# A two-layer transformer trunk with 32 experts: the per-layer-input product moved behind the last group's gate products, the router's weight sums taken later, fewer filler matmuls

### Which function is being tuned?

```python
for i in range(DEPTH):
    mix = dsa_attention(h, w_in_a[i], w_o_a[i], slopes)    # layer 1: moba_attention with shared k, v
    h = layer_norm(ALPHA * h + mix, ln_g[i, 0], ln_b[i, 0])
    ffn = hier_moe(h, w_router_group[i], b_router_group[i], w_router_expert[i],
                   b_router_expert[i], w_gate[i], w_up[i], w_down[i])
    # an expert: (silu(x @ w_gate[e]) * (x @ w_up[e])) @ w_down[e]; w_gate, w_up 1024x512, w_down 512x1024
    h = layer_norm(ALPHA * h + ffn, ln_g[i, 1], ln_b[i, 1])
    ple = (p[i] @ w_ple[i]) * jax.nn.sigmoid(h @ w_ple_gate[i])   # p 256x256, w_ple 256x1024, w_ple_gate 1024x1024
    h = layer_norm(ALPHA * h + ple, ln_g[i, 2], ln_b[i, 2])
```

### What was edited?

The PLE product leaves the place behind the last group and is taken inside it, after the last group's gate products and ahead of the turning of its weights and its up products, into banks 0, 1, 6 and 7; the last group's scatter, its two turnings and the gate's banks move to other banks. `w_ple` leaves the ring: its 1 MB goes into the buffer of `hT`, which nobody reads during the expert stage, by a load issued ahead of the loads of the seventh group. (A branch for more than 32 rows an expert takes the product again.) The ring's order shifts by one slot. The setup sums over the router's weights are taken after the index projection's third product instead of before it, into bank 7; the loads of `p` get their own semaphore and are issued after the first load of key and value weights. In the router the logit products go between the turnings, half a block at a time, and of the fillers there one of two is left at the second place and none at the third; the filler pair ahead of the last quarter of down products is gone.

```diff
--- before.py
+++ after.py
...
@@ -230,17 +230,18 @@
 
         dense = [cols(w_in_a[0], IQ0, IDXW), cols(w_in_a[0], K0, 2 * KV), cols(w_in_a[0], Q0, 512),
                  cols(w_in_a[0], Q0 + 512, 512), cols(w_o_a[0], 0, 512), cols(w_o_a[0], 512, 512),
-                 (w_ple[0].rearrange("(k p) n -> p k n", p=P), PC, D), cols(w_pg[0], 0, 512),
-                 cols(w_pg[0], 512, 512), cols(w_kv, 0, 2 * KV), cols(w_q_b[0], 0, 512),
+                 cols(w_pg[0], 0, 512), cols(w_pg[0], 512, 512), cols(w_kv, 0, 2 * KV), cols(w_q_b[0], 0, 512),
                  cols(w_q_b[0], 512, 512), cols(w_o_b[0], 0, 512), cols(w_o_b[0], 512, 512),
-                 (w_ple[1].rearrange("(k p) n -> p k n", p=P), PC, D), cols(w_pg[1], 0, 512),
-                 cols(w_pg[1], 512, 512)]
+                 cols(w_pg[1], 0, 512), cols(w_pg[1], 512, 512)]
         A_IDX = 0
-        W_KV, W_Q, W_O, W_PLE = (1, 9), (2, 10), (4, 12), (6, 14)
+        W_KV, W_Q, W_O, W_PG = (1, 8), (2, 9), (4, 11), (6, 13)
         K_BANK = (6, 4)
-        BEFORE = (6, 14, len(dense))
-        TURN = BEFORE[0] % SLOTS
-        assert all(n % SLOTS == TURN for n in BEFORE[:DEPTH]) and len(dense) - BEFORE[1] <= SLOTS
+        PLE_BANK = (0, 1, 6, 7)
+        BEFORE = (6, 13, len(dense))
+        for S_ in main + more:
+            S_.turn = BEFORE[layer_of[S_]] % SLOTS
+        assert len(dense) - BEFORE[1] <= SLOTS and (NGRP * GCH) % SLOTS == 0
...
+        def comb_bank(place, k):
+
+            return k + 2 if place is LAST else k
+
+        def wturn_bank(place):
+
+            return bank[4 if place is LAST else 7]
+
+        def mturn_bank(place):
+
+            return bank[2 if place is LAST else 6]
...
             sp.dma_start(wr[:, :, :, :], w_router).then_inc(small_in, 16)
             sp.dma_start(brow[0:1, :, :], b_router).then_inc(small_in, 16)
             sp.dma_start(cols_ln[:, :, :, :], ln_cols).then_inc(small_in, 16)
+            load_dense(W_KV[0])
             for layer in range(DEPTH):
-                sp.dma_start(psb[:, layer, :, :], p[layer, 0, :, :].rearrange("(b p) c -> p b c", p=P)).then_inc(small_in, 16)
-            for j in range(W_KV[0], BEFORE[0]):
+                sp.dma_start(psb[:, layer, :, :], p[layer, 0, :, :].rearrange("(b p) c -> p b c", p=P)).then_inc(p_in, 16)
+            for j in range(W_Q[0], BEFORE[0]):
                 load_dense(j)
             for layer in range(DEPTH):
                 S, M = main[layer], more[layer]
                 for c in range(SLOTS):
 
                     j = BEFORE[layer] + c - SLOTS
-                    if j >= 0:
+                    if layer and j < BEFORE[layer - 1]:
+                        sp.wait_ge(main[layer - 1].used, NGRP * GCH - (BEFORE[layer - 1] - j - 1))
+                    elif j >= 0:
                         sp.wait_ge(dense_used, j + 1)
                     load_expert(S, layer, 0, c, FIRST if c < GCH else MIDDLE)
                 for c in range(SLOTS, NGRP * GCH):
+                    if c == (NGRP - 2) * GCH:
+                        sp.wait_ge(router_dot, TB * layer + TB)
+                        sp.dma_start(ple_w, w_ple[layer].rearrange("(k p) n -> p k n", p=P)).then_inc(small_in, 16)
                     sp.wait_ge(S.used, c - SLOTS + 1)
                     load_expert(S, layer, 0, c, FIRST if c < GCH else LAST if c >= (NGRP - 1) * GCH else MIDDLE)
...
@@ -927,7 +952,7 @@
             for layer in range(DEPTH):
                 attention(layer, attn[layer])
                 router(layer)
-                passes(dve, layer, expert_group, next_round)
+                passes(dve, layer, expert_group, next_round, ple_again)
                 for b in range(TB):
                     if b:
                         for j in range(2):
@@ -940,11 +965,8 @@
                     for j in range(2):
                         m = 2 * b + j
                         dve.wait_ge(gate_sig, 4 * layer + m + 1)
-                        if m < 3:
-                            dve.wait_ge(ple_dot, 3 * layer + m + 1)
-                        else:
-                            dve.wait_ge(dense_used, W_PLE[layer] + 1)
-                        link(V.tensor_tensor(gated[:, m, :], bank[m][:, :], gate[:, m, :], ALU.mult))
+                        dve.wait_ge(ple_dot, 4 * layer + m + 1)
+                        link(V.tensor_tensor(gated[:, m, :], bank[PLE_BANK[m]][:, :], gate[:, m, :], ALU.mult))
                         dve.wait_ge(rows_ready, 4 * (3 * layer + 1) + m + 1)
                         link(V.scalar_tensor_tensor(acc[:, b, j * 512:(j + 1) * 512], acc[:, b, j * 512:(j + 1) * 512],
                                                     ALPHA, gated[:, m, :], ALU.mult, ALU.add))
@@ -977,9 +999,9 @@
                                         h[:, b, (4 * j + k) * P:(4 * j + k + 1) * P], ident[:, :])
                     ins.then_inc(turned, 1)
 
-            def turn_sums(layer, b):
-
-                for j in range(2):
+            def turn_sums(layer, b, *halves):
+
+                for j in halves:
                     pe.wait_ge(mixed, 4 * layer + 2 * b + j + 1)
                     for k in range(4):
                         ins = transpose(bank[2 * b + j][:, k * P:(k + 1) * P],
@@ -1011,18 +1033,17 @@
                 w = dense_slot(A_IDX)
                 for n in range(2):
                     columns(bank[4][:, n * T:(n + 1) * T], w, n * P, P)
+                columns(bank[5][0:IDX_DIM + IDX_HEADS, 0:T], w, IK0 - IQ0, IDX_DIM + IDX_HEADS).then_inc(dense_used, 1)
                 pe.wait_ge(consts_ready, 7)
-                mm(bank[6][:, 0:DEPTH * 2 * (NG + NE)], ones[:, :], logit_sums.rearrange("p l i n -> p (l i n)"),
+                mm(bank[7][:, 0:DEPTH * 2 * (NG + NE)], ones[:, :], logit_sums.rearrange("p l i n -> p (l i n)"),
                    start=True, stop=True).then_inc(setup_dot, 1)
-
-                columns(bank[5][0:IDX_DIM + IDX_HEADS, 0:T], w, IK0 - IQ0, IDX_DIM + IDX_HEADS).then_inc(dense_used, 1)
 
...
             def turn_p():
-                pe.wait_ge(small_in, SMALL_LOADS)
                 pe.wait_ge(idx_copied, 5)
+                pe.wait_ge(p_in, 16 * DEPTH)
...
@@ -1046,7 +1067,6 @@
                     for b in range(TB):
                         turned_here(event, b)
                     index_projections()
-                    pe.wait_ge(consts_ready, 10)
...
                     elif layer == 0:
                         index_products()
+                        pe.wait_ge(consts_ready, 10)
+                    if layer and b == 0:
+                        pe.wait_ge(gate_sig, 4 * layer)
...
             def router(layer, event):
 
                 o = [bank[4 + 2 * b][:, 0:NG + NE] for b in range(TB)]
-                turn_sums(layer, 1)
-                for b in range(TB):
-                    for k in range(KC):
-                        if k % 4 == 0:
-                            turned_here(event, b, k + 3)
+                def logit_products(b, half_):
+                    turned_here(event, b, 4 * half_ + 3)
+                    for k in range(4 * half_, 4 * half_ + 4):
                         ins = mm(o[b], hT[:, k, b * P:(b + 1) * P], wr[:, layer, k, :], start=(k == 0), stop=(k == KC - 1))
-                    ins.then_inc(router_dot, 1)
+                    return ins
+
+                turn_sums(layer, 1, 0)
+                logit_products(0, 0)
+                turn_sums(layer, 1, 1)
+                logit_products(0, 1).then_inc(router_dot, 1)
+                logit_products(1, 0)
+                logit_products(1, 1).then_inc(router_dot, 1)
                 stay_warm(2, bank[3])
 
                 ahead0, ahead1 = (bank[5][:, i * NE:(i + 1) * NE] for i in range(TB))
@@ -1168,13 +1198,26 @@
                 pe.wait_ge(routed, TB * layer + 1)
                 mm(ahead0, tri[:, :], assign[:, 0, :], start=True, stop=True)
                 mm(ahead1, ones[:, :], assign[:, 0, :], start=True, stop=False)
-                stay_warm(2, bank[3])
+                stay_warm(1, bank[3])
                 pe.wait_ge(routed, TB * layer + 2)
                 mm(ahead1, tri[:, :], assign[:, 1, :], start=False, stop=True).then_inc(ranked, 1)
                 for b in range(TB):
                     ins = mm(total, ones[:, :], assign[:, b, :], start=(b == 0), stop=(b == TB - 1))
                 ins.then_inc(ranked, 1)
-                stay_warm(1, bank[3])
+
+            def ple(layer, m):
+
+                b, j = divmod(m, 2)
+                for c in range(PC):
+                    ins = mm(bank[PLE_BANK[m]][:, :], pT[:, layer, c, b * P:(b + 1) * P],
+                             ple_w[:, c, j * 512:(j + 1) * 512], start=(c == 0), stop=(c == PC - 1))
+                return ins
+
+            def ple_again(M):
+
+                for m in range(4):
+                    ins = ple(layer_of[M], m)
+                ins.then_inc(M.comb, 1)
 
             def expert_group(S, n, g, turn, q, r, place):
 
...
@@ -1221,30 +1264,31 @@
```

(97 more changed lines are left out.)

8 lines of the change are left out of this document (5 added, 3 removed).

### Where does the old version spend its time?

One profiled execution on the slowest core, in us unless ns is written; L12 is line 12 of the kernel. 1 busy time (PEld: TensorE's weight loads), 2 busy tenths in 40 slices (PEclk: granted clock), 3 DMA queues, 4 the chain that ended last, 5 costly groups with the idle time before them and its releaser, 6 DMA issues.

```text
span 1213.6 us, 12013 instructions
## 1 busy us (share of the span) xinstructions
PE 934.4 (77%) x5038; PEld 405.6 (33%) x5038; DVE 269.1 (22%) x700; ACT 181.1 (15%) x417; POOL 22.6 (2%) x34
## 2 busy tenths in 40 slices
PE   6999976768585867677999997767676776767786
PEld 5875431213131312122478552212121222212232
DVE  3643410101010101011544361010101010101055
ACT  1232210101010101010233240100010101101021
POOL 1000100000000000000110000000000000000000
PEclk8999988888797989798999998888988878888889
DMA  9933699999999999999953269999999999999940
GB/s 354 386 130 118 272 429 427 429 429 425 429 427 429 429 428 429 427 427 403 386 217 140 70 252 429 429 427 427 429 426 429 429 427 430 427 427 429 412 175 35
DMA packets 52069, 439.19 MB, mean 362 GB/s; under 512 B 3891, under 2 KB 5555, under 8 KB 29491
## 3 DMA queue, kind: packets, MB, share of 16 engines
q1 hardware_dynamic: 51058, 437.38, 87.1%
q10 hardware_dynamic: 576, 1.05, 0.2%
q0 software_dynamic: 384, 0.05, 0.0%
HBM read 437.42 MB, written 1.05 MB: 361 GB/s over the span
## 4 chain that ended last, share of the span: by engine, by line
DMA 51%; PE 43%; SPq 2%; DVE 2%; issue 1%; ACT 0%; DVEq 0%
DMA ring<-in_w_gate 19%; DMA ring<-in_w_down 17%; DMA ring<-in_w_up 15%; PE bank L1207 12%; PE bank L998 6%; PE bank L1006 6%; PE bank L1239 5%; PE bank L1121 5%; PE bank L1193 3%; SPq L348 2%; PE bank L1294 2%; PE bank L1095 1%; PE bank L1112 1%; PE bank L1162 1%; DMA scratch<-in_p 1%
## 5 line engine op out<-in xcount | busy, mean ns | idle before, releaser
L1207 PE MATMUL bank<-ring,scratch 128*32 128x512 f32 x2048 | 318.1, 677 | 126.2 <-DMA ring<-in_w_up 80.1
L1239 PE MATMUL bank<-ring,scratch 128*32 128x512 f32 x1024 | 177.9, 725 | 90.8 <-DMA ring<-in_w_down 79.7
L1207 PEld LDWEIGHTS bank<-ring,scratch 128*32 128x32 f32 x2048 | 71.8, 121 | 330.1 <-issue 163.6
L1239 PEld LDWEIGHTS bank<-ring,scratch 128*32 128x32 f32 x1024 | 38.8, 129 | 217.9 <-DMA ring<-in_w_down 113.7
L893 DVE TENSOR_TENSOR acc<-acc,bank 128x512 f32<-128x512 f32 x64 | 42.0, 677 | 297.3 <-PE bank L1272 297.3
L1193 PE MATMUL bank<-scratch,h 128*128 128x128 f32 x512 | 72.4, 292 | 21.1 <-DVE acc L893 21.0
L998 PE MATMUL bank<-hT,ring 128*128 128x256 f32 (+2 forms) x464 | 85.5, 342 | 0.0
L1193 PEld LDWEIGHTS bank<-scratch,h 128*128 128x128 f32 x512 | 64.2, 200 | 55.5 <-issue 34.1
L525 ACT ACTIVATE scratch<-bank,cols_ln 128x128 f32<-128x128 f32 x128 | 51.7, 453 | 204.9 <-PE bank L1193 203.4
L998 PEld LDWEIGHTS bank<-hT,ring 128*128 128x128 f32 (+1 forms) x464 | 73.7, 192 | 10.4 <-issue 2.6
L1006 PE MATMUL bank<-ring,hT 128*128 128x512 f32 (+1 forms) x192 | 70.3, 522 | 0.0
(11 more groups left out here) (149 smaller groups left out, 531.7 us busy)
## 6 DMA issues: line engine op xcount, KB each, us to landing
ring<-in_w_gate SPq DMA_DIRECT2D x64, 2048.0 KB, 21.0
ring<-in_w_up SPq DMA_DIRECT2D x64, 2048.0 KB, 21.1
ring<-in_w_down SPq DMA_DIRECT2D x64, 2048.0 KB, 18.5
ring<-in_w_ple_gate SPq DMA_DIRECT2D x4, 2048.0 KB, 22.2
ring<-in_w_in_a SPq DMA_DIRECT2D x3, 2048.0 KB, 17.3
ring<-in_w_o_a SPq DMA_DIRECT2D x2, 2048.0 KB, 20.8
ring<-in_w_q_b SPq DMA_DIRECT2D x2, 2048.0 KB, 21.1
ring<-in_w_o_b SPq DMA_DIRECT2D x2, 2048.0 KB, 19.6
```

Source lines behind the costliest of these rows:

```text
L1207: ins = mm(o[lane, :], xgT[:, k, lane], expert_row(first_slot, kind, quarters, e, k), start=(k == 0), stop=(k == GATE_ROWS - 1))
L1239: return mm(bank[4 + half_][lane, :], midT[:, k, lane], expert_row(c, DOWN, in_quarters(DOWN, place), e, k)[:, half_ * 512:(half_ + 1) * 512],
```

### How fast was the old version?

| what | value |
|---|---|
| median of three runs | 1213.39 us (1207.01 to 1218.0) |
| profiled execution: its own time, its span | 1215.43 us, 1213.6 us |
| TensorE matmul busy | 934.4 us (77%) |
| VectorE, ScalarE busy | 269.1 us (22%), 181.1 us (15%) |
| mean granted TensorE clock | 0.888 |
| DMA, slices inside an expert stage | 429 GB/s, busy share 9 of 9 |
| chain of waits, shares of the span | DMA 51%, PE 43%, SP queue 2%, DVE 2% |
| DMA pieces of the chain | w_gate 19%, w_down 17%, w_up 15% |
| PE pieces of the chain | L1207 12%, L998 6%, L1006 6%, L1239 5%, L1121 5% |
| all PLE products (L1294), 32 matmul instructions | 19.1 us busy |
| one normalization on VectorE at the end of the chain (L587 to L594) | 1206.36 to 1208.36 us |

### Did it help?

The kernel now needs 0.78% less time.

The changed kernel takes 1205.91 us (median of five runs, 1202.11 to 1206.45) against 1214.04 us for the kernel before beside it: a ratio of 0.9922 with a 95% interval of 0.9892 to 0.9951. It is 8.1 us faster by the medians and 9.5 by the ratio, where 13 were forecast. "By the medians" is the difference of two medians; the ratio with its interval is a second estimate of the same gain, and here the two differ by up to 2 us.

A forecast was written before the change was run, and what follows sets the result against it. Layer ends were taken as serial (last down weights closing a saturated DMA stream, VectorE's adds, PLE product), the start as TensorE waiting for VectorE. 4.5 + 2 x 3.5 + 2 x 1.2 = 13.9 us, 13 kept: 1200.4; expected 1200.5, range 1193 to 1209.

The forecast's parts named there:

- The outcome that was held likeliest: Whole kernel: a time faster by over 1%, chance 0.56; within 1% had 0.41 and slower 0.03.
- The start, forecast 4.5 us: Kernel start: the third index product fills TensorE's 4.6 us wait for the router's sums; 4.5 us gained.
- The layer's ends, forecast 6 us each before the load: Each layer's end: the PLE product no longer stands ahead of the gate's products; about 6 us a layer.
- 8 less 2: Layer's end: 8 us for gate products starting near 1167 instead of 1175.1, less 2 for half clock.
- about 3 us as the clock's price: Layer's end: half clock after idling cost the PLE product about 3 us and now falls on the gate's products.
- The PLE product inside the last group costs nothing: Last group: 16 instructions of 0.43 us lie in TensorE's wait for the up weights and cost nothing.
- The PLE weights ahead of the last down load, forecast 2.45 us a layer: DMA chain: 1 MB now ahead of the last down load, at 429 GB/s, adds 2.45 us a layer.
- The router, forecast 1.2 us gained a layer: Router: half a 1.37 us filler pair, interleaved logits and the third filler together give about 1.2 us a layer.
- the sum of 13.9: Whole kernel: 4.5 for the start, 2 x 3.5 for the ends, 2 x 1.2 for the routers; 13 kept.
- The way to a slower time that was named: Gather, gate products, last quarter: half clock on some 15 us a layer, 30 more in all, near 1230; slower: chance 0.03.

### Why was the prediction right in direction and too large by 5 us?

The kernel became 8.1 us faster (1214.04 to 1205.91 us, ratio 0.9922, interval 0.9892 to 0.9951); 1200.5 us was forecast, with a range of 1193 to 1209. The outcome that was held likeliest, over 1% faster, did not come: it is 0.8%. **The main cause of the measured gain** is two pieces of serial work that went away. The new order at the start alone (the router's weight sums taken behind the third index product), put into the kernel before, takes 1207.98 us against 1214.02 (ratio 0.9937, interval 0.9914 to 0.996). With the PLE product's move into the last group alone, net of its earlier load, the kernel takes 1207.68 us (0.9954, 0.994 to 0.9969). That is 6.0 and 6.3 us by the medians, 7.6 and 5.6 by the ratios. **The cause of what is missing** is the filler matmuls that were taken out, and with them TensorE's clock behind the router. With all fillers put back (at two places of the router and ahead of the last quarter of down products) the changed kernel takes 1199.65 us (ratio to the kernel before 0.9867, interval 0.984 to 0.9894), 6.3 us less than without them by the medians. Of the 5.1 us between the two traces 4.3 lie in the two routers and 1.2 in the layers' ends. The start, which the fillers don't touch, adds 2.1, and the expert stages take back 2.5; so the run shows what the fillers are worth in all, and the traces don't place the whole of it.

**The start, forecast 4.5 us.** TensorE stood idle for 4.6 us, waiting for VectorE, ahead of the third index product. With the start alone put in the end of attention comes 7.3 us earlier. The step was right and its term too small: it counted the idle time and not the half clock behind it. After the wait the granted clock was 0.50 until 26 us, and the 50 matmuls there took 10.15 us, where the same work takes about 7.35 at full clock (an estimate from the durations in the run with the start alone). 4.6 and 2.8 make the 7.3. In the changed kernel's own trace only 5.2 us of it are seen (105.34 us for 110.50), since its first 48 products took 12.46 us there and 10.60 in the three other traces with this start. The rows show 5 and 6 matmuls in two stretches of 2 us where the others have 11, though the clock reads 1.00; no run explains it.

**The layer's ends, forecast 6 us each before the load.** From the last add to the first gate product of layer 1 it was 12.8 us and is 5.3, and the first sixteen gate matmuls take 8.4 us instead of 6.9. 7.5 less 1.5 is 6, where the forecast had 8 less 2; it had named about 3 us as the clock's price and took off 2 without a reason. In layer 0 it is 11.7 to 5.0 and 6.9 to 7.5, so 6.2. The mechanism was right, and the agreement of the size is partly luck, because the forecast read the dearest of the old ends. The first twelve PLE matmuls took 8.24 us there, and 7.08, 7.08 and 5.39 us in the three other ends with the old order. From the landing of the last down load to the end of the first sixteen gate matmuls four ends in the old order take 25.51 us on average and four in the new order with fillers 21.00: 4.5 us, not 6.

The windows of the changed kernel around the end of layer 1 (window, us, busy us of PE, PEld, DVE, ACT, POOL, granted clock, DMA share, GB/s) show TensorE idle from 1158 on, the clock at 0.50, 1.2 GHz, when its work starts again, and back at 1.00, 2.4 GHz, from 1168:

```profile
1158.00:1160.00 2.00, 0.00 (x0) 0.00 (x0) 1.38 (x4) 0.00 (x0) 0.00 (x0) 1.00 0.50 174
1160.00:1162.00 2.00, 0.00 (x0) 0.00 (x0) 1.69 (x11) 0.00 (x0) 0.00 (x0) 0.65 0.11 38
1162.00:1164.00 2.00, 1.38 (x7) 1.38 (x8) 1.93 (x5) 1.04 (x2) 0.00 (x0) 0.50 0.03 8
1164.00:1166.00 2.00, 2.00 (x5) 1.03 (x4) 1.69 (x11) 2.00 (x7) 0.00 (x0) 0.50 0.00 0
1166.00:1168.00 2.00, 2.00 (x4) 0.86 (x3) 2.00 (x5) 1.38 (x3) 0.00 (x0) 0.65 0.00 0
1168.00:1170.00 2.00, 2.00 (x6) 0.93 (x5) 2.00 (x4) 0.00 (x0) 0.00 (x0) 1.00 0.00 0
```

The Trainium skill says on the page "TensorE: Matmul & The Clock Gate", Part 1, "What's actually happening", that the default state is throttled and activity releases it. These rows agree; a row of the last section, where the clock fell with TensorE busy, does not fit so simply.

**The PLE product inside the last group costs nothing: right.** TensorE still waits for the last down load afterwards. It is idle from 1148 to 1150 us, 0.00 us busy, and the load lands at 1150.78. And with the product there but its load left out, the two expert stages (from the first group's later gate products to the landing of the last down load) take 435.58 and 434.02 us, no longer than the 434.89 to 435.66 us of the kernels that take the product behind the group.

**The PLE weights ahead of the last down load, forecast 2.45 us a layer.** Six expert stages with this load take 437.67 us on average, six without it 435.05: 2.6 us. The estimate of 1 MB at the stream's 429 GB/s was right to 0.2 us. The Trainium skill says on the page "DMA: Bandwidth & Descriptors", section "Queues, rings and completion order", that each DMA engine consumes its ring's descriptors in order. The stage times agree.

**The router, forecast 1.2 us gained a layer: this is the step that failed.** It priced the fillers at the time that they take and not by the clock of the work behind them, and with the new order of the logit products counted 1.2 us of that as won. The stage is measured from the turning ahead of the router to the first group's later gate products. With one of the three fillers left at the router's second and third places it takes 23.27 to 23.59 us, in four routers of four (the changed kernel, and the same without its PLE load). With the same order and all fillers it takes 20.98 and 21.59 us. In the old order with all fillers it takes 21.65 to 21.67 us in four routers of six, and 23.93 and 25.49 us in the two others, where the clock fell all the same. So taking the fillers out costs about 2 us. The new order of the logit products gives 0.7 us in layer 1 (21.65 to 20.98) and 0.1 in layer 0 (21.67 to 21.59), where the clock fell for a while. Without the fillers the first gather takes 1.67 to 2.09 us in four routers of four, instead of 0.9 in seven of eight, and the first sixteen gate matmuls 3.45 to 3.64 us instead of 1.92 in eight of eight. In the pair of traces the stage lost 1.6 us in layer 1; in layer 0 it gained 0.3 us only because the kernel before had its own router at half clock in that execution. Against the forecast of 2.4 us won in both layers that is 3.7 us of the 4.9 us between the sum of 13.9 and the 9.0 us of the traces. The ends, less their loads, gave 5.1 us where 7.0 were forecast, and the start 0.7 us more than forecast.

**The fillers ahead of the last quarter, not in the sum.** Behind the last load sixteen down matmuls took 1.92 us in eight cases of eight with fillers; without them 1.92, 2.82, 3.36 and 3.57 us, and the first scatter of layer 0 1.82 instead of 1.07. In the changed kernel that is 1.65 us in layer 0 and 1.44 us in layer 1. A part comes back on the gate's first sixteen matmuls, which take 8.66 to 8.97 us in the four new ends with fillers and 7.45 to 8.59 us in the four without. The whole end takes 21.0 us on average with fillers (20.8 to 21.2) and 21.6 without (20.5 to 22.6). So the fillers there are worth about 0.6 us a layer, less than they look and less than the spread.

The way to a slower time that was named, a fall of the clock in the gather, the gate products and the last quarter, is what happened, at a little over a quarter of its size: a gather (1.2 us more in layer 1), sixteen gate matmuls (1.5 us) and the last quarter (1.4 us) were slow, not 15 us of work a layer. It had been given as an outcome by itself and no part of it stood in the sum.

With all fillers kept, 1199.65 us lies within 1 us of the forecast. That is no proof of the sum: its trace has 7.3 us from the start where 4.5 were forecast, 3.0 from the routers for 2.4, and 3.8 from the ends less their loads for 7.0.

**What stays open.** How much of the routers' 2 us belongs to the one filler at the second place and how much to the one at the third was not tried, nor why routers with all fillers fell to half clock in some cases. The mean of the expert stages with fillers back (438.3 us) lies 1.3 us above that of the changed kernel (437.05 us), so that at the landing of the last down load only 0.5 and 1.2 us of the routers' 2.0 and 2.3 are left; no run explains it.

### What carries over to other kernels?

Price a filler matmul by the clock of the work behind it, not by the time it takes: with the 2.1 us of fillers at its second and third places this router was 2 us shorter than with a third of them, since the products behind it ran at full clock. Price an idle stretch with the half clock behind it: filling 4.6 us of idle at the start saved 7.3 us. Where an idle stretch stays and only the work behind it is moved away, the half clock falls on the next work (sixteen gate matmuls at 8.4 us instead of 6.9), and that belongs in the sum. Read a cost from more than one place where the trace has it, since the same twelve matmuls took from 5.4 to 8.2 us. A load of 1 MB put ahead of the last one of a stream at 429 GB/s cost 2.6 us here, close to its bytes at the stream's rate.

### What did the runs show of the hardware that was not expected?

The same router with the same fillers does not always keep the clock. In the old order it ran at 1.00 in four cases and fell to 0.50 in two. With the start alone put in, TensorE was busy throughout when it fell in the router of layer 1 (window, us, busy us of PE, PEld, DVE, ACT, POOL, granted clock, DMA share, GB/s):

```profile
694.00:696.00 2.00, 2.00 (x21) 2.00 (x20) 1.13 (x10) 0.38 (x2) 0.00 (x0) 1.00 0.87 311
696.00:698.00 2.00, 2.00 (x14) 1.64 (x14) 1.80 (x16) 0.76 (x4) 0.00 (x0) 0.91 0.97 401
698.00:700.00 2.00, 1.96 (x6) 0.82 (x5) 1.95 (x15) 2.00 (x2) 0.00 (x0) 0.50 0.94 401
```

The work ahead of the fall is the router's logit products, with PEld as busy as PE. The same work stands ahead of the routers that stayed at 1.00, and no run shows what decides it. The fall makes one stage of the same code differ by up to 4 us (21.65 and 25.49 us for the router of layer 1), so one pair of traces does not settle a difference of this size.
